# A transformer backbone on one core: retrieval inside the products stage, four gathered blocks in the first layer

## Chip, core and metric

The kernel runs on one core of one Trainium2 chip. The metric is the time of one execution on the device in microseconds; the number of a kernel is the median of its runs. The core's engines are TensorE (PE for matmuls, PEld for its weight loads), VectorE (DVE), ScalarE (ACT), GpSimd (POOL) and SyncE (SP). SP only issues DMAs here; POOL issues DMAs, the indirect ones among them, and computes a little.

## What is computed

Two layers over 256 context and 512 latent tokens of width 1024, all in float32: norm, a mixer of three head groups, norm, and a retrieval feed-forward. The change touches the last part alone:

```python
def peer_ffn(h, wq, subkeys, u_tab, v_tab):
    def block(hb):
        q = (hb @ wq).reshape(PEER_BLOCK, PEER_HEADS, 2, PEER_DK // 2)
        s = jnp.einsum('thpd,hpnd->thpn', q, subkeys)
        top_s, top_i = lax.top_k(s, PEER_TOPK)
...
        best_s, pos = lax.top_k(cand_s, PEER_TOPK)
        idx = jnp.take_along_axis(cand_i, pos, axis=-1)
        g = jax.nn.softmax(best_s, axis=-1)
        a = jax.nn.gelu(jnp.einsum('td,thkd->thk', hb, u_tab[idx]), approximate=False)
        return jnp.einsum('thk,thkd->td', g * a, v_tab[idx])
```

Each token picks 16 of 16384 experts for each of 8 heads, so 128 experts, weighs gelu(u_e . h) with a softmax over the scores, and sums the rows v_e with these weights. The first layer does it for all six blocks of 128 tokens, the last one for the four latent blocks.

## The kernel before

Tokens are handled in passes of two blocks (256 tokens). The experts lie in 128 tiles of 128 experts, each 1024 columns of u and 1024 of v. There are two ways to do a pass.

A **dense pass** computes every expert for every token. Its stages are: norm (`norm`, `hP` is the normalized input, transposed, `hS` its split into a high and a low part); retrieval (queries on TensorE at L994, scores at L979, top-16 lists on VectorE in `head_lists` and `positions`, L1546 to L1633, and `look_up`, L1641; POOL multiplies comparison masks by indices in its `products`, L514); gate build, in which 64 groups of one-hot matrices (VectorE L2036) are multiplied (TensorE L1057) into a gate matrix `G` of 128 x 256 per partition; the dense stage; and the residual additions. For each tile the dense stage splits the fp32 weights into a high part (ScalarE copies, L1391 for u and L1407 for v) and a low part (VectorE subtractions, L2050 and L2102). TensorE does 24 matmuls for u (`up`, L1080) and 12 for v (`down`, L1095). Gelu (L1400), gating (VectorE L2093) and the split of the gated activations (L1403, L2096) stand between.

A **gathered pass** needs u for all experts, but v only for the chosen ones. Its products stage (`up_gathered`, L1031; splits L1325 and L2010; gelu L1333) runs the 24 matmuls a tile and stores the activations of all experts and tokens to DRAM (`hx`, POOL L553). Later POOL gathers from there, for each of the 128 slots of a block, one activation per token (`take_activations`, L521), and one row of v per token (`take_row`, L534, 512 KB each). VectorE multiplies the activations by the gates (L2066) and adds each row with its weight to a sum (`add_row`, L2081). So 128 activations and 128 rows belong to each block of 128 tokens. These gathers are put into the dense stages of later passes: `row_plan` deals the rows to the tiles, over eight row buffers that lie where used-up parts of `G` were; POOL waits for `gfull` (tile done) or `acc_done` (row added) before it fills one.

The program is fixed in order on each engine. `first_block(l)` is 0 in layer 0 and 2 in layer 1. The first pass is gathered, the rest are dense:

```python
def dense_passes(layer):
    return range(first_block(layer) + 2, NB, 2)
def gathered_in(layer, b0):
    n = len(dense_passes(layer))
    at = (b0 - first_block(layer) - 2) // 2
    return [tb for tb in range(2) if tb * n // 2 == at]
```

So layer 0 has one gathered and two dense passes, each dense stage carrying one gathered block (128 rows); layer 1 has one gathered and one dense pass, whose dense stage carries two (256 rows). Of a block's activations POOL takes 24 (`EARLY`) during the retrieval, 72 more (up to `BUILT` = 96) during the gate build, and the others in the dense stage. Each stage ends when four engines have drained (`stage_end`, L334 to L338); nothing of the next one begins before. SP streams tiles into four slots of `ring`, in order.

## Time and profile before

| | us |
|---|---|
| median of 3 runs (lowest, highest) | 6110.79 (6107.43, 6113.71) |
| the profiled execution | 6092.9 |
| its span | 6091.3 |
| TensorE busy, of the span | 4993.3 (82%) |
| VectorE busy | 3734.6 (61%) |
| ScalarE busy | 2246.2 (37%) |
| POOL busy | 1864.8 (31%) |
| granted clock, mean | 0.922 |

Durations below come from the profiled execution; a difference found there is applied to the median of the runs. The stretches named below are stages, cut where the last of the four engines has ended its drain. "Gathers" are POOL's indirect DMAs: what is shown as their busy time is the time in which POOL issues them, not the transfer. The granted clock is a share of TensorE's full 2.4 GHz; 0.5 is 1.2 GHz.

### The profile page before, as it was taken

The numbers are of one execution on the slowest core, as the hardware profiler recorded it, in microseconds if no ns is written. First come the engines' busy times: TensorE is split into PE (matmuls) and PEld (weight loads), VectorE is DVE, ScalarE is ACT, GpSimd is POOL, SyncE is SP. The second block draws the span as 40 slices with busy tenths as digits, with TensorE's granted clock in tenths as the row PEclk, the third lists the DMA queues.
The fourth block names the chain that finished last, engine by engine and source line by source line (L and its number), as shares of the span: only waits on it lengthen the run. The fifth ranks groups of instructions, "written<-read, shape, count | busy, mean of one in ns | idle before, by whom it ended". The sixth has DMA issues, their size and how long they took to land. (4 is left out here: it accounts for less than half of the span.)

```text
span 6091.3 us, 89841 instructions
## 1 busy us (share of the span) xinstructions
PE 4993.3 (82%) x30378; PEld 4310.4 (71%) x30378; DVE 3734.6 (61%) x6968; ACT 2246.2 (37%) x4072; POOL 1864.8 (31%) x1610
## 2 busy tenths in 40 slices
PE   8879787698479999838999976697759983898996
PEld 4546676698469999737999944476649973777785
DVE  1662544643755888775688826615374457588897
ACT  1220431344274444345444412204114435543443
POOL 0000030111361444165144300001211116487773
PEclk9889998899799999979999987799979997999998
DMA  3221022465116889403688821110227740489996
GB/s 130 97 83 42 18 66 94 161 228 195 55 55 212 310 319 349 163 13 126 238 318 319 320 84 58 60 42 26 75 80 230 228 155 7 153 337 344 344 356 268
DMA packets 231149, 1029.26 MB, mean 169 GB/s; under 512 B 45248, under 2 KB 45376, under 8 KB 165856
## 3 DMA queue, kind: packets, MB, share of 16 engines
q1 hardware_dynamic: 109440, 662.75, 31.0%
q0 software_dynamic: 121568, 364.86, 16.1%
q8 instruction: 60, 0.98, 0.1%
q14 instruction: 81, 0.66, 0.0%
HBM read 981.03 MB, written 46.43 MB: 169 GB/s over the span
## 5 line engine op out<-in xcount | busy, mean ns | idle before, releaser
L1080 PEld LDWEIGHTS PS<-hS,wS 128*128 128x128 f32 x9216 | 1165.1, 193 | 113.6 <-issue 57.3
L1080 PE MATMUL PS<-hS,wS 128*128 128x256 f32 x9216 | 1182.5, 284 | 73.9 <-ACT wS L1391 50.3
L1095 PE MATMUL PS<-wS,gS_ 128*128 128x512 f32 x4608 | 1132.5, 394 | 37.9 <-ACT wS L1407 25.4
L534 POOL DMA_INDIRECT arena<-in_experts,arena x512 | 810.2, 1582 | 910.7 <-DVE arena L2081 614.7
L1095 PEld LDWEIGHTS PS<-wS,gS_ 128*128 128x128 f32 x4608 | 839.1, 189 | 222.5 <-DVE gS_ L2096 31.4
L1031 PE MATMUL PS<-hS,wS 128*128 128x256 f32 x6144 | 742.3, 284 | 102.3 <-ACT wS L1325 102.3
L1031 PEld LDWEIGHTS PS<-hS,wS 128*128 128x128 f32 x6144 | 741.9, 193 | 102.6 <-issue 102.6
L521 POOL DMA_INDIRECT arena<-hx,arena x512 | 637.5, 1245 | 290.5 <-issue 142.5
L2081 DVE SCALAR_TENSOR_TENSOR arena<-arena 128x1024 f32<-128x1024 f32 x508 | 652.0, 1284 | 19.1 <-DMA arena<-in_experts,arena 14.3
L2050 DVE TENSOR_TENSOR wS<-ring,wS 128x1024 fp32r<-128x1024 f32 x384 | 468.5, 1220 | 199.0 <-ACT wS L1391 193.2
L1391 ACT ACTIVATE wS<-ring 128x1024 fp32r<-128x1024 f32 x384 | 407.2, 1060 | 482.8 <-PE PS L1080 421.3
L2010 DVE TENSOR_TENSOR wS<-ring,wS 128x1024 fp32r<-128x1024 f32 x256 | 313.4, 1225 | 425.1 <-ACT wS L1325 425.1
L2102 DVE TENSOR_TENSOR wS<-ring,wS 128x1024 fp32r<-128x1024 f32 x384 | 470.4, 1225 | 110.2 <-ACT wS L1407 106.2
L1403 ACT ACTIVATE gS_<-arena 128x256 fp32r<-128x256 f32 x384 | 160.4, 418 | 778.9 <-DVE arena L2093 745.3
L1407 ACT ACTIVATE wS<-ring 128x1024 fp32r<-128x1024 f32 x384 | 400.7, 1044 | 5.5 <-remote 3.6
L994 PE MATMUL PS<-arena,ring 128*128 128x256 f32 x1280 | 301.8, 392 | 44.6 <-DVEq L337 30.7
L553 POOL DMA_DIRECT2D hx<-arena x256 | 138.1, 539 | 603.9 <-ACT arena L1333 603.6
L994 PEld LDWEIGHTS PS<-arena,ring 128*128 128x128 f32 x1280 | 244.9, 196 | 91.2 <-issue 58.8
L1057 PE MATMUL PS<-wS,arena 128*128 128x128 f32 x1536 | 226.4, 292 | 101.0 <-issue 85.7
L719 PE MATMUL PS<-ring,arena 128*128 128x256 f32 x1152 | 255.9, 384 | 44.6 <-DVEq L337 41.6
L1325 ACT ACTIVATE wS<-ring 128x1024 fp32r<-128x1024 f32 x256 | 269.1, 1052 | 61.7 <-DVEq L337 55.2
L1057 PEld LDWEIGHTS PS<-wS,arena 128*128 128x128 f32 x1536 | 191.0, 196 | 137.0 <-issue 135.1
(294 smaller groups left out, 6008.2 us busy)
## 6 DMA issues: line engine op xcount, KB each, us to landing
ring<-in_experts SPq DMA_DIRECT2D x384, 1024.0 KB
ring<-in_experts SPq DMA_DIRECT2D x256, 512.0 KB
ring<-in_wcat SPq DMA_DIRECT2D x80, 1024.0 KB
ring<-in_wq SPq DMA_DIRECT2D x40, 1024.0 KB
hx<-arena POOLq DMA_DIRECT2D x256, 128.0 KB, 4.3
arena<-xs POOLq DMA_DIRECT2D x34, 512.0 KB, 6.6
arena<-in_rpb POOLq DMA_DIRECT2D x96, 128.0 KB, 2.6
xs<-arena POOLq DMA_DIRECT2D x20, 512.0 KB, 2.9
```

The costliest lines, as they stand in the source:

```text
L521: pool.indirect_dma_start(out=aX[n][:, k:k + 1], out_offset=None, in_=hx, in_offset=bass.IndirectOffsetOnAxis(ap=eidx[:, tb, k:k + 1], axis=0)
L534: pool.indirect_dma_start(out=vX[:, j, :], out_offset=None, in_=d["experts"].rearrange("l c p (h f) -> (l c p h) f", h=2), in_offset=bass. ...
L994: mm = pe.matmul(bank[n % 4][:, 0:PASS], w[:, m, k, :], hP[:, k, :], start=(k == 0), stop=(k == KD - 1))
L1031: mm = pe.matmul(bank[c % 2][:, 0:PASS], u[:, k, :], hS[:, h, k, :], start=(part == 0 and k == 0), stop=(part == 2 and k == KD - 1))
L1057: mm = pe.matmul(bank[4 + g][:, q * P:(q + 1) * P], oneA[g % 2][:, q, :], oneB[g][:, q, :].bitcast(F32), start=True, stop=True)
L1080: mm = pe.matmul(bank[c % 2][:, 0:PASS], u[:, k, :], hS[:, h, k, :], start=(part == 0 and k == 0), stop=(part == 2 and k == KD - 1))
L1095: mm = pe.matmul(bank[4 + 2 * tb + h], gS_[:, 2 * (c % 2) + g, tb * P:(tb + 1) * P], wS[:, 2 + v, 512 * h:512 * h + 512], start=(start and ...
L1391: act.activation(wS[:, 0, :], ring[:, sl, 0:D], ACT.Copy).then_inc(s["u_hi"], 1)
L1407: act.activation(wS[:, 2, :], ring[:, c, D:2 * D], ACT.Copy).then_inc(s["v_hi"], 1)
L2050: dve.tensor_tensor(wS[:, 1, :], ring[:, c % SLOTS, 0:D], wS[:, 0, :].bitcast(F32), ALU.subtract).then_inc(s["u_lo"], 1)
L2081: op = dve.scalar_tensor_tensor(out=yX[n], in0=vX[:, j, :], scalar=aX[n][:, k:k + 1], in1=yX[n], op0=ALU.mult, op1=ALU.add)
L2102: dve.tensor_tensor(wS[:, 3, :], ring[:, c % SLOTS, D:2 * D], wS[:, 2, :].bitcast(F32), ALU.subtract).then_inc(s["slot_free"], 1)
```

## The change

Layer 0 now has two gathered passes (blocks 0 and 1, 2 and 3) and one dense pass (4 and 5); layer 1 keeps one and one. Norm and retrieval of the following pass run inside the products stage of a gathered pass: after five tiles VectorE takes the variance, TensorE transposes the rows after eight tiles, the queries run in one block after 16 tiles (`MEET` x 4), and the rest of the retrieval on VectorE is cut into steps by `yield`, one step per tile (0.6 in the second products stage). Between two steps the generator can ask to be left alone until a given tile (`yield pause`, tile 65; ScalarE's exponentials stand after tile 64). In the second products stage of layer 0, POOL gathers all 128 activations and rows of block 0 and 64 (`FEW`) activations of block 1; VectorE adds the rows to `yU`, over six buffers, and POOL stores the sum to DRAM (`ys`) at the end, as it does the indices of blocks 2 and 3 (`ix`). The dense stage of layer 0 then carries blocks 1, 2 and 3 (384 rows), that of layer 1 blocks 2 and 3 (256 rows). `EARLY` is no longer used: nothing is gathered in a retrieval; the gate build takes 80 activations at most (`BUILT`), in layer 0 the 64 that block 1 still lacks. The last stores of a dense stage cover up to six blocks. The activations of a products stage are stored by SP instead of POOL, each after the load of the same slot's next tile. The subkeys are loaded once a layer. The split of `hP` into `hS` moves to the end of the products stage, since `hS` is in use until then.

```diff
-def dense_passes(layer):
-    return range(first_block(layer) + 2, NB, 2)
-def gathered_in(layer, b0):
-    n = len(dense_passes(layer))
-    at = (b0 - first_block(layer) - 2) // 2
-    return [tb for tb in range(2) if tb * n // 2 == at]
+def gathered_passes(layer):
+    return range(first_block(layer), NB - 2, 2)
+def beside_products(layer):
+    return [0] if layer < DEPTH - 1 else []
+def beside_dense(layer):
+    return [b for b in range(first_block(layer), NB - 2) if b not in beside_products(layer)]
...
     due, free = [], [8 + 4 * j for j in range(bufs)]
-    step = (total - 18) / (PK - 7 - free[2]) if blocks > 1 else total / (PK - 1 - free[-1])
-    start = free[0] + lead if blocks > 1 else free[-1]
+    step = (total - 18) / (PK - 7 - free[2])
...
+            def products(l, f):
...
+                def load(i, sl, queries):
+                    sp.wait_ge(s["slot_free"], i * SLOTS + (base + queries + sl - SLOTS + 1))
+                    sp.dma_start(ring[:, sl, 0:D], d["experts"][l][bass.ds(i * SLOTS + sl, 1), :, 0:D].rearrange("o p f -> p (o f)")
+                                 ).then_inc(w_ready[sl], 16)
+                def store(i, sl):
+                    sp.wait_ge(s["xgelu_done"], i * SLOTS + (q * PK + sl + 1))
+                    sp.dma_start(to[bass.ds(i * (SLOTS * P * PASS) + sl * P * PASS, P * PASS), :]
+                                 .rearrange("(p t) o -> p (t o)", t=PASS), hX[:, sl, :]).then_inc(hx_out[sl], 16)
...
+                with sp.Fori(1, MEET) as i:
+                    for sl in range(SLOTS):
+                        load(i, sl, 0)
+                        store(i - 1, sl)
+                for j in range(WQ_TILES):
+                    sp.wait_ge(s["slot_free"], base + MEET * SLOTS + j - SLOTS + 1)
+                    sp.dma_start(ring[:, j % SLOTS, :], d["wq"][l][j]).then_inc(w_ready[j % SLOTS], 16)
+                with sp.Fori(MEET, PK // SLOTS) as i:
+                    for sl in range(SLOTS):
+                        load(i, sl, WQ_TILES)
+                        store(i - 1, sl)
...
-                stream(d["experts"][l], PK, D)
-                for _ in dense_passes(l):
-                    stream(d["wq"][l], WQ_TILES)
-                    stream(d["experts"][l], PK)
+                for f in gathered_passes(l):
+                    products(l, f)
+                stream(d["experts"][l], PK)
...
+                late = beside_dense(l)
+                ahead = FEW if early else 0
                 load_pass(f0)
                 load_keys()
                 pool.wait_ge(s["x_stored"], 16 * stored)
...
+                products(0)
+                products(1)
+                end(f"topk{l}{f0}x")
+                for f in gathered_passes(l):
+                    second = f > f0
...
+                    for tb in range(2):
+                        pool.dma_start(gx[l, f + tb], sels[tb][:, 2, :]).then_inc(s["gx_out"], 16)
+                    if f + 4 < NB:
+                        pool.wait_ge(s["xn_ready"], t["normed"])
+                        load_pass(f + 4)
+                    if not second:
+                        products(0)
+                        products(1)
...
+                        rows0 = t.get("rows", 0)
+                        take_activations(3, f0, range(32))
+                        pool.wait_ge(s["xn_ready"], t["normed"])
+                        products(0)
+                        pool.wait_ge(s["s_done"], 8 * (t["pass"] + 1))
+                        for r in range(P):
+                            if r == SECOND_HALF:
+                                products(1)
+                            if r >= len(vU):
+                                pool.wait_ge(s["acc_done"], rows0 + r - len(vU) + 1)
+                            take_row(vU[r % len(vU)], r % len(vU), vA[:, 0], r)
+                            if r < P - 32:
+                                take_activations(3, f0, [r + 32])
+                            if r >= P - FEW:
+                                take_activations(0, f0 + 1, [r - (P - FEW)])
+                        t["rows"] = rows0 + P
+                        pool.wait_ge(s["ix_out"], 32)
+                        pool.wait_ge(s["acc_done"], t["rows"])
+                        pool.dma_start(ys, yU).then_inc(s["y_out"], 16)
+                        pool.wait_ge(s["y_out"], 16)
...
+                b0 = NB - 2
+                dn = t.get("dense", 0)
+                built = min(P, ahead + BUILT)
+                take_activations(0, late[0], range(ahead, built))
+                end(f"gbuild{l}{b0}")
...
+                due, buf, prev, use, seen, free = row_plan(len(late), NV)
+                rest = [(n, k) for n in range(len(late)) for k in range(built if n == 0 else 0, P)]
...
+                order = [(b, k) for b in late for k in range(P)]
+                rows0 = t.get("rows", 0)
+                for r, (b, k) in enumerate(order):
+                    while later and len(rest) - len(later) <= head + r * (len(rest) - head) // (len(order) - 56):
...
+                    norm(2)
+                    with pe.Fori(2, MEET) as i:
+                        for c in range(SLOTS):
+                            up_gathered(i, c, 0)
+                    t["tiles"] = base + MEET * SLOTS
+                    queries()
+                    with pe.Fori(MEET, PK // SLOTS) as i:
+                        for c in range(SLOTS):
+                            up_gathered(i, c, WQ_TILES)
...
+                    act.wait_ge(s["xp_in"], 32 * (t["pass"] + 1))
+                    norm_scales([f + 2, f + 3], xl, xp)
+                    for c in range(SLOTS):
+                        step_gathered(1, c, 0)
+                    norm_columns([f + 2, f + 3], 1, hP)
+                    with act.Fori(2, MEET - 1) as i:
+                        for c in range(SLOTS):
+                            step_gathered(i, c, 0)
+                    for c in range(SLOTS):
+                        step_gathered(MEET - 1, c, 0, last=(c == SLOTS - 1))
+                    queries()
+                    high_gathered(MEET, 0, WQ_TILES)
+                    with act.Fori(MEET, GATES) as i:
+                        for c in range(SLOTS):
+                            step_gathered(i, c, WQ_TILES)
+                    gates()
+                    with act.Fori(GATES, PK // SLOTS - 1) as i:
+                        for c in range(SLOTS):
+                            step_gathered(i, c, WQ_TILES)
+                    for c in range(SLOTS):
+                        step_gathered(PK // SLOTS - 1, c, WQ_TILES, last=(c == SLOTS - 1))
+                    high_of_h()
+                    t["tiles"] += PK + WQ_TILES
+                    t["products"] = t.get("products", 0) + 1
+                    end(f"up{l}{f}")
+                for b0 in (NB - 2,):
...
                 for h in range(HEADS):
-                    head_lists(h, 8 * ps_ + h + 1)
+                    yield from head_lists(h, 8 * ps_ + h + 1)
                     if h == HALF - 1:
-                        positions(0, 2 * ps_ + 1)
+                        yield from positions(0, 2 * ps_ + 1)
+                    if h == HALF:
+                        yield -1
...
                 dve.wait_ge(s["gexp"], 2 * ps_ + 2)
-                positions(1, 2 * ps_ + 2)
+                yield 0
+                yield from positions(1, 2 * ps_ + 2)
+                yield 0
...
+                yield pause
                 dve.wait_ge(s["gready"], 2 * ps_ + 2)
+                dve.wait_ge(s["gx_out"], stored)
...
+                    xb = q * PK
+                    steps = retrieve(t["pass"], 32 * (q + 1), 4 * GATES + 1)
...
+                    def some_steps(c):
+                        taken["steps"] += 0.6 if second else 1.0
+                        while taken["steps"] >= 1 and taken["from"] <= c:
+                            taken["steps"] -= 1
+                            taken["from"] = next(steps, 0)
+                    def early_row():
+                        k = taken["rows"]
+                        taken["rows"] = k + 1
+                        if k % 32 == 0:
+                            weigh(3, k // 32, t["gates"])
+                        add_row(3, yU, vU[k % len(vU)], k % len(vU), k)
...
+                    for c in range(5):
+                        low_gathered(c)
+                    norm_variance([f + 2, f + 3])
+                    low_gathered(5)
+                    for i in range(2):
+                        norm_rows(i, xl, xp)
+                    for c in range(6, 9):
+                        low_gathered(c)
+                    for i in range(2):
+                        norm_columns(i, f + 2 + i, 1, hP)
+                    t["norm"] += 2
+                    for c in range(9, MEET * SLOTS):
+                        low_gathered(c)
+                    while next(steps) >= 0:
+                        pass
+                    for c in range(MEET * SLOTS, PK):
+                        low_gathered(c)
+                        some_steps(c)
+                        while second and taken["rows"] < min(P, (c - MEET * SLOTS - 1) * P // (PK - 4 - MEET * SLOTS)):
+                            early_row()
+                    for _ in steps:
+                        pass
+                    t["pass"] += 1
+                    if f + 4 < NB:
+                        indices(False)
+                    else:
...
+                    late = beside_dense(l)
+                    due, buf, prev, use, seen, free = row_plan(len(late), NV)
+                    order = [(n, k) for n in range(len(late)) for k in range(P)]
```

## Rows read from the trace of the kernel before

**Rows 1.** Windows: us, busy us (count) of PE, PEld, DVE, ACT, POOL; clock; DMA share; GB/s
```profile
1117.00:3524.80 2407.80, 2110.24 (x13996) 1936.22 (x13996) 1654.76 (x2616) 1123.50 (x2009) 879.64 (x678) 0.95 0.60 216
4560.70:6061.70 1501.00, 1284.49 (x8534) 1163.70 (x8534) 1058.41 (x1506) 645.65 (x1133) 777.46 (x663) 0.95 0.68 244
1117.00:1496.10 379.10, 371.06 (x3072) 370.89 (x3072) 156.71 (x128) 174.86 (x257) 71.80 (x133) 0.99 0.71 233
995.60:1117.00 121.40, 67.21 (x320) 56.88 (x320) 101.95 (x524) 11.42 (x26) 15.94 (x6) 0.78 0.15 52
1496.10:1511.70 15.60, 3.53 (x16) 3.28 (x16) 6.61 (x12) 10.07 (x17) 0.00 (x0) 0.61 0.00 0
1496.10:1651.60 155.50, 72.19 (x342) 60.94 (x342) 108.17 (x530) 21.50 (x43) 38.85 (x30) 0.73 0.16 55
1651.60:1772.90 121.30, 75.70 (x512) 63.84 (x512) 78.15 (x64) 105.88 (x320) 93.43 (x72) 0.92 0.01 0
1772.90:2499.50 726.60, 722.29 (x4608) 658.44 (x4608) 555.33 (x645) 347.01 (x513) 271.49 (x169) 1.00 0.77 283
2499.50:2510.40 10.90, 0.00 (x0) 0.00 (x0) 7.34 (x6) 0.01 (x1) 1.67 (x3) 0.63 0.56 229
5217.30:6048.20 830.90, 765.81 (x4608) 668.17 (x4608) 705.57 (x777) 343.46 (x513) 571.28 (x424) 0.99 0.87 322
6048.20:6061.70 13.50, 0.00 (x0) 0.00 (x0) 9.70 (x8) 0.00 (x0) 2.20 (x4) 0.63 0.39 155
1660.00:1756.00 96.00, 67.23 (x466) 56.40 (x467) 71.07 (x58) 96.00 (x293) 78.04 (x59) 1.00 0.01 0
5414.80:5865.30 450.50, 413.03 (x2479) 358.59 (x2478) 401.86 (x436) 183.07 (x275) 356.39 (x275) 0.99 0.93 345
5900.00:6000.00 100.00, 92.94 (x568) 80.92 (x567) 90.93 (x101) 41.85 (x63) 63.68 (x42) 1.00 0.98 383
```

**Rows 2.** Groups by line in the dense stage of layer 1: busy, mean ns | idle before
```profile
L534 POOL DMA_INDIRECT arena<-in_experts,arena x256 | 369.3, 1443 | 162.1 <-DVE arena L2081 95.8 <-issue 51.8 <-DVE arena L2078 14.5
L2081 DVE SCALAR_TENSOR_TENSOR arena<-arena 128x1024 f32<-128x1024 f32 x254 | 327.3, 1289 | 18.8 <-DMA arena<-in_experts,arena 14.3 <-issue 1.4 <-DVE arena L2066 0.4
L521 POOL DMA_INDIRECT arena<-hx,arena x160 | 197.6, 1235 | 71.2 <-issue 46.3 <-DVE arena L2093 24.9
```

**Rows 3.** Timeline of the same stage, POOL and then VectorE: start us, us
```profile
5414.81 1.99 POOL L534 DMA_INDIRECT arena<-in_experts,arena  x1 [0.30 <-issue]
...
5446.34 0.95 POOL L521 DMA_INDIRECT arena<-hx,arena  x1 [0.30 <-issue]
5447.60 2.01 POOL L534 DMA_INDIRECT arena<-in_experts,arena  x1 [0.30 <-issue]
5449.91 2.36 POOL L534 DMA_INDIRECT arena<-in_experts,arena  x1 [0.30 <-issue]
...
5446.39 1.28 DVE L2081 SCALAR_TENSOR_TENSOR arena<-arena 128x1024 f32<-128x1024 f32 x1
5447.58 1.22 DVE L2102 TENSOR_TENSOR wS<-ring,wS 128x1024 fp32r<-128x1024 f32 x1
5449.91 1.22 DVE L2050 TENSOR_TENSOR wS<-ring,wS 128x1024 fp32r<-128x1024 f32 x1
```

**Rows 4.** Timeline of POOL in the first gate build: its last gather
```profile
1766.03 0.94 POOL L521 DMA_INDIRECT arena<-hx,arena  x1 [0.30 <-issue]
```

**Rows 5.** Timeline of the first retrieval: VectorE, VectorE, TensorE's last scores, VectorE
```profile
1010.79 0.87 DVE L1554 MAX8 arena<-arena 128x8 f32<-128x128 f32 x4 [15.26 <-ACT arena L1301]
...
1064.90 0.87 DVE L1554 MAX8 arena<-arena 128x8 f32<-128x128 f32 x4
...
1065.95 1.15 PE L979 MATMUL PS<-arena 128*128 x8 [0.65 <-ACT arena L1306]
...
1106.04 9.09 DVE L1641 TENSOR_REDUCE arena<-arena 128x64 f32<-128x1024 f32 x8
```

**Rows 6.** Timeline of TensorE at the start of the dense stage of layer 1
```profile
5218.55 4.92 PE L1080 MATMUL PS<-hS,wS 128*128 128x256 f32 x24 [14.01 <-ACT wS L1391]
```

571 lines of the change are left out of this document (300 added, 271 removed).

## The prediction

> **What bounds the kernel now.** I read four views in this order. First the drains that close each stage (L337, 41 per engine) as cuts, and the windows between them: the feed-forward part takes 2407.8 us in layer 0 and 1501.0 in layer 1 [rows 1]. In layer 0 that is one products stage (379.1), and then twice: norm with retrieval (155.5, of which the norm 15.6), gate build (121.3), dense stage (726.6) and residuals (10.9). Layer 1 has it once, with a dense stage of 830.9 that carries 256 gathered rows instead of 128. The products stage and the 128-row dense stage are TensorE's: it is busy 371.06 of 379.1 and 722.29 of 726.6 us. The retrieval isn't: TensorE works 67.21 of 121.4 us, the rest is VectorE alone.
>
> Second, the groups of the 256-row dense stage [rows 2]: POOL's queue holds 256 row gathers and 160 gathers of activations. From 5414.8 (row 40) to 5865.3 us (row 200) it issued 275 of them [rows 1], 1.638 us each, with almost no wait: there POOL's queue is full, and TensorE drops to 92%.
>
> Third, the timeline of POOL against VectorE [rows 3]. An indirect DMA takes 0.95 us beside a row addition (L2081) and 2.01 to 2.36 beside a weight split (a TENSOR_TENSOR, L2050 or L2102); 0.30 us of issue follows each. So a gather costs 1.25 us, and in that stretch (2479 matmuls at 36 a tile: 68.9 tiles of 6.54 us with 4.0 gathers each) the splits and gate products add the rest of a tile, 6.54 - 4.0 x 1.25, about 1.55 us. This share goes by tile, not by gather: my main choice below.
>
> Fourth, the gate build [rows 1, 4]: 72 gathers, the last at 1766.03, after it 6.9 us until the stage ends. POOL ends that stage.
>
> **The change, term by term.** Layer 0 loses a whole dense pass (norm and retrieval 155.5, build 121.3, dense 726.6, residuals 10.9) and gets a second products stage with its rows; the one dense stage left carries 384 rows. In both layers the norm and retrieval of the next pass move into the products stages.
>
> *Products stage with a retrieval.* 379.1 stays, as TensorE-bound. The queries run in one block after tile 16. The TensorE part of a retrieval lasts from 995.6 to 1067.1 [rows 5], 71.5 us, in part at the low clock (0.78 in the stage); now the engine arrives busy. VectorE does five heads and the first positions meanwhile: from 1010.79 to 1064.90 it did just those [rows 5], so they hide. I take 70 with the restart (bounds 65 and 75). Norm: between 3.5 (its transposes alone) and 15.6 (the stage now) [rows 1]; ScalarE stops for squares and two table loads while only one tile is ready, so 10. The rest of the retrieval is dealt out, one step per tile; VectorE is busy 156.71 of 379.1 us, 1.7 us per tile free, and a step is about 1 us. But the first generator pauses until tile 65 with its allowance piling up, so the tail comes at once: the eight reductions of 9.09 us and 2.5 ahead of them [rows 5], 11.5 us, minus about 3.5 of slack: 8 (0 to 11.5); ScalarE's exponentials, put after tile 64, fall beside it. Indices and the split of h at the end overlap the last stores: 2. Sum 379 + 70 + 10 + 8 + 2 = 469; 471 in layer 1 with the transposes of the selections. The store of activations moves from POOL to SP, behind the load of the same slot of the next group; a load then waits for the gelu of a tile whose slot was freed at about the same moment, with three tiles (9 us) of prefetch: nothing, and 2 us a group at worst would show as more. The keys load once a layer, and the rows of the next pass by POOL before its products: nothing, they hid and hide.
>
> *Second products stage (layer 0).* POOL takes 32 activations, waits for the normalized rows and the first half of VectorE's comparisons, and then, with all row gathers queued behind, for the scores of the eighth head: 16 tiles x 2.96 = 47, norm 10, queries 67: 124 us. Then 128 rows and 96 + 64 activations: 288 gathers. At 1.25 each 360, plus 112 tiles with one split each, 0.6 (1.55 x 1.22 / 3.28, the split's share of VectorE's two-input work): 67; 430 with rounding, products 8, last tiles, store of the sum and its landing 15. 577 us. VectorE takes each row in order and stands ahead of the split of the next tile, so TensorE goes at POOL's pace, 4.0 us a tile. VectorE's own sum is 157 + 128 x 1.29 + 102 + 12 = 436 [rows 1, 2], TensorE's 379 + 72 = 451: both under it. Bounds: 507 (1.25 flat) and 619 (1.64 flat).
>
> *Gate build.* Layer 0: 64 gathers instead of 72; those at the end, with VectorE done, cost 0.94 + 0.30 [rows 4], so 10 less: 111. Layer 1: 80, so 131.
>
> *Dense stage with 384 rows.* The plan deals 43 rows by tile 30 and 3.49 a tile after; activations come 240 over the first 328 rows. In today's 256-row stage the 40th row gather went out at 5414.81, 197.5 us in [rows 3]; POOL was already full, so the same here. Then 288 rows and 211 activations to row 328: 499 x 1.25 = 624, plus 82 tiles x 1.55 = 127: 751, at 9.1 us a tile. The last 16 tiles carry rows only: POOL needs 5.9 us, VectorE more: 6.34 us a tile today (568 matmuls in 100 us, 5900 to 6000 [rows 1]) at 2.27 rows, plus 1.22 rows x 1.28 = 7.9; 16 x 7.9 = 126. Sum 197 + 751 + 126 = 1074. Bounds: VectorE's pace throughout (tiles 30 to 128 at 7.9) 971, and 1.638 a gather 1141. The DMA engines: today 0.87 x 830.9 = 723 us of work; 128 rows more were 0.87 x 830.9 - 0.77 x 726.6 = 163; so 886 of 1074 [rows 1]: not the bound.
>
> *Rest.* Layer 1's dense stage has 16 more gathers while POOL is full: 851 (831 to 857). Residuals with four gathered blocks: 10.9 + 3 x 2.4 (VectorE 9.70 against 7.34 us for one more [rows 1]) = 18. First norm and retrieval stay.
>
> Layer 0: 469 + 577 + 111 + 1074 + 18 = 2249, from 2407.8: -159. Layer 1: 471 + 131 + 851 + 13.5 = 1466.5, from 1501.0: -34.5. Together -193 on 6092.9: 5900 for a profiled run. The median of the runs, 6110.8, stands 17.9 above; so 5918.
>
> **A rule against it.** The row additions took 0.95 us of a gather beside them, though both their big inputs lie in SBUF [rows 3]. The Trainium skill (SBUF — State Buffer, Who interferes with whom) says that a VectorE instruction with two SBUF inputs contends with a GpSimd instruction that reads SBUF. The trace agrees for the splits and not for the additions; by the rule each addition too would hold POOL back. That is the first rival.
>
> **Rivals.**
> 1. *Additions hold POOL back once gathers are dense* (the slower side). Place: second products stage and the 384-row stage. Price as for splits, 0.48 of their time: 0.6 us x 128 and x 288 = 250. 5918 + 250 = 6168. It turns the sign from 0.46 us an addition on. Against: the 0.95 in a stretch where POOL is full. 0.03.
> 2. *The clock falls in the POOL-paced stretches.* 24 matmuls took 4.92 us at half clock [rows 6] and 371.06 / 128 = 2.90 at full. At worst all doubles: 98 tiles x 11.3 instead of 9.1 and 7.9, and 112 tiles x 5.8 instead of 4.0: 436, so up to 6354; half of it already turns the sign. Against: in the gate build TensorE was 70% busy in short pieces and the granted clock was 1.00 for 96 us; the 256-row stage had 0.99 at 92%. For: at 9.1 us a tile it is 62% busy. The Trainium skill (TensorE: Matmul & The Clock Gate, HAM oscillation — how this bites in real kernels) tells of loops whose wait in every tile drops the clock. 0.05.
> 3. *VectorE's queue doesn't hide the dealt steps.* What lay behind the fifth head, 1064.9 to 1117 = 52 us, comes back in three stages, less the 8 counted for each: +132, 6050. For: a split waits behind a step on an engine that works in order. Against: the split is needed only for the last third of a tile's matmuls. 0.12.
> 4. *The slow share goes by gather:* 1.64 flat. 384-row stage +67, second products stage +42, build +3: 6030. 0.12.
> 5. *POOL is less disturbed, 1.25 flat:* VectorE bounds the dense stage (971) and the products stage takes 507: -173, 5745. 0.06.
>
> **Numbers.** My forecast has 0.62; its own bounds (the products stage with rows 545 to 600, the 384-row stage 1045 to 1105, 3 us either way for three more stages) give 5848 to 5981. Rivals 3 and 4 lie at 6050 and 6030, so the range goes to 6065; below to 5835, short of rival 5. Left out are rivals 1, 2, 5 (0.14) and tails. 0.2% is 12 us, about what a measurement here can tell from no change. Faster: rivals 3 to 5 and the forecast, 0.92, less 0.02 for tails: 0.90. Same 0.03, slower 0.07.
>
> **What would show it.** Products stages near 469, 577, 471 us; POOL's queue without waits from tile 20 to row 328 of the 384-row stage, at 1.5 us a gather; there TensorE near 62% and its clock at 1.0; gate builds of 111 and 131. Wrong, if gathers take well over 1 us beside a row addition (rival 1), if the clock stands at half for long stretches (2), if TensorE waits for the splits in the tiles after 16 (3), or if the period of a gather is 1.64 at the longer tile (4).

## The result

Over nine runs of the changed kernel and ten of the kernel before on the same chip the medians are 6072.2 and 6113.6 us. One of the nine took 6185.3 us at a lower granted clock (0.897, the others 0.904 to 0.912); without such slow runs the ratio is 0.9923 (0.9913 to 0.9933): 0.8% faster where 3.2% was forecast, and above the range. The changed kernel's profiled execution took 6032.6 us, against 6092.9 before: -60 where -193 was forecast. It stands 39.6 us below the median of the runs, where the forecast took over 17.9 from the kernel before: of the 154 us by which the median is too high, 133 lie in stages shown below and 22 in this difference; in which stage the other executions are longer, no trace shows.

The windows of the changed kernel, cut at its drains (columns as in [rows 1]):

```profile
1124.30:1603.10 478.80, 450.78 (x3408) 437.05 (x3408) 263.26 (x664) 236.64 (x332) 18.22 (x10) 0.97 0.61 192
1603.10:2254.60 651.50, 509.61 (x3414) 478.15 (x3414) 418.10 (x791) 234.99 (x331) 403.51 (x332) 0.88 0.74 249
2254.60:2372.00 117.40, 80.19 (x512) 68.58 (x512) 78.33 (x64) 107.82 (x320) 84.21 (x64) 0.92 0.05 18
2372.00:3490.40 1118.40, 836.27 (x4608) 710.25 (x4608) 871.20 (x908) 340.88 (x512) 783.54 (x654) 0.91 0.84 305
4538.30:5018.00 479.70, 450.80 (x3414) 437.12 (x3414) 262.64 (x658) 236.76 (x332) 17.16 (x8) 0.97 0.60 190
5018.00:5149.90 131.90, 75.43 (x512) 63.65 (x512) 78.14 (x64) 105.87 (x320) 101.05 (x80) 0.90 0.08 26
5149.90:5987.40 837.50, 768.29 (x4608) 669.63 (x4608) 706.19 (x776) 343.08 (x512) 579.26 (x440) 0.98 0.86 320
```

In order: the products stage of layer 0 (forecast 469), the second one (577), gate build (111), the stage with 384 rows (1074); then layer 1's products stage (471), build (131) and dense stage (851). Residuals took the forecast 18 and 13.5. Two stages hold most of the miss: the second products stage, +74.5, and the 384-row stage, +44. The two other products stages add 10 and 9, the build 6, and layer 1's dense stage gives back 13.5. Layer 0's part went from 2407.8 to 2384.7, layer 1's from 1501.0 to 1462.5. The first retrieval also ended 7 us later than before (1124.3 for 1117.0), outside both.

**Second products stage.** The timeline of POOL, its first row gather and its last gather:

```profile
1750.05 0.97 POOL L570 DMA_INDIRECT arena<-in_experts,arena  x1 [4.99 <-PE PS L1053]
...
2228.62 0.94 POOL L564 DMA_INDIRECT arena<-hx,arena  x1 [0.30 <-issue]
```

and its groups between them (busy, mean ns | idle before):

```profile
L564 POOL DMA_INDIRECT arena<-hx,arena x160 | 192.4, 1203 | 48.9 <-issue 48.9
L570 POOL DMA_INDIRECT arena<-in_experts,arena x128 | 159.3, 1244 | 79.2 <-DVE arena L2172 39.7 <-issue 34.5 <-PE PS L1053 5.0
```

The 288 gathers took 192.4 + 159.3 + 48.9 + 34.5 = 435 us, 1.51 each; the forecast was 427 to 430. So the pace of the queue was right, and what was missing stands around it. The first row gather goes out 147.0 us into the stage (forecast 124: +23). POOL then waits 39.7 us for row additions (forecast none: +40, less 3 for the products, which take 4.7 and not 8). From the last gather's end to the stage's end it is 25 us (forecast 15: +10).

**384-row stage.** Row 40 goes out after 191.5 us (forecast 197), row 328 after 782.3 more (751), and 144.6 us remain (126):

```profile
2563.51 0.94 POOL L570 DMA_INDIRECT arena<-in_experts,arena  x1 [0.30 <-issue]
...
3345.79 1.79 POOL L570 DMA_INDIRECT arena<-in_experts,arena  x1 [0.30 <-issue]
```

**Table loads.** ScalarE's groups in the first products stage: each of the 15 turns of its last loop begins with a table for its copies and then loads one for the gelu. The kernel before had no such loads in its loop.

```profile
L1440 ACT ACT_TABLE_LOAD x17 | 21.8, 1283 | 0.3
L1432 ACT ACT_TABLE_LOAD x15 | 19.2, 1283 | 1.1
```

**Stalls with nothing missing on record.** ScalarE's largest wait in the 384-row stage that is for no engine (us in total, times, longest):

```profile
ACT wS L1515 <- remote: 164.9, 31, 18.3
```

and the longest of these on the timeline:

```profile
3117.91 1.06 ACT L1531 ACTIVATE wS<-ring 128x1024 fp32r<-128x1024 f32 x1 [1.81 <-issue]
...
3132.68 0.95 POOL L564 DMA_INDIRECT arena<-hx,arena  x1 [0.30 <-issue]
3137.22 1.06 ACT L1515 ACTIVATE wS<-ring 128x1024 fp32r<-128x1024 f32 x1 [18.25 <-remote]
```

"Remote" is a wait whose releaser the profile does not find. L1515 splits the next tile's u. It waits for the tile's landing and for TensorE's last u matmuls; these ended at 3118.5, and the last recorded increment of the tile's semaphore is at 3109.9. Still ScalarE begins at 3137.22, some 4 us after POOL's last gather, when the DMA queues have just run empty (DMA share 0.80 from 3130 to 3135, 0.06 from 3135 to 3140). I took this at first for a weight tile that lands late; the experiments say otherwise.

### The profile page after: what moved, and what is told of

The parts are those of the page before. It is cut to its first block and busy times, and to the rows that moved or that the text cites. A ratio compares the mean times of both kernels' runs of the same rounds, so it can differ in the third digit from the quotient of the medians.

```text
span 6030.9 us, 84643 instructions
## 1 busy us (share of the span) xinstructions
PE 4772.8 (79%) x28324; PEld 4077.3 (68%) x28324; DVE 3723.6 (62%) x6790; ACT 2083.1 (35%) x3589; POOL 2202.2 (37%) x1871
## 5 line engine op out<-in xcount | busy, mean ns | idle before, releaser
L1104 PE MATMUL PS<-hS,wS 128*128 128x256 f32 x9216 | 1210.7, 294 | 273.2 <-ACT wS L1432 160.1
L570 POOL DMA_INDIRECT arena<-in_experts,arena x768 | 1000.3, 1302 | 461.6 <-DVE arena L2172 233.1
L564 POOL DMA_INDIRECT arena<-hx,arena x768 | 922.0, 1200 | 539.3 <-DVEq L349 251.7
L2172 DVE SCALAR_TENSOR_TENSOR arena<-arena 128x1024 f32<-128x1024 f32 x762 | 981.6, 1288 | 126.4 <-DMA arena<-in_experts,arena 89.8
L1168 PE MATMUL PS<-hS,wS 128*128 128x256 f32 x6144 | 849.1, 294 | 232.7 <-ACT wS L1515 117.9
L1183 PE MATMUL PS<-wS,gS_ 128*128 128x512 f32 x3072 | 801.0, 408 | 139.8 <-DVE wS L2308 47.3
L2195 DVE TENSOR_TENSOR wS<-ring,wS 128x1024 fp32r<-128x1024 f32 x384 | 469.4, 1224 | 540.6 <-ACT wS L1432 485.3
L1183 PEld LDWEIGHTS PS<-wS,gS_ 128*128 128x128 f32 x3072 | 567.5, 194 | 310.3 <-issue 70.2
L1432 ACT ACTIVATE wS<-ring 128x1024 fp32r<-128x1024 f32 x384 | 403.6, 1052 | 63.2 <-DVEq L349 55.2
L2274 DVE TENSOR_TENSOR wS<-ring,wS 128x1024 fp32r<-128x1024 f32 x256 | 312.0, 1219 | 171.3 <-ACT wS L1515 153.6
L1515 ACT ACTIVATE wS<-ring 128x1024 fp32r<-128x1024 f32 x256 | 270.5, 1057 | 343.9 <-remote 209.0
L1440 ACT ACTIVATE arena<-PS 128x256 f32<-128x256 f32 x384 | 147.1, 383 | 667.5 <-PE PS L1104 514.0
L2308 DVE TENSOR_TENSOR wS<-ring,wS 128x1024 fp32r<-128x1024 f32 x256 | 313.4, 1224 | 27.7 <-ACT wS L1531 18.9
L796 PEld LDWEIGHTS PS<-ring,arena 128*128 128x128 f32 x1152 | 221.2, 193 | 79.4 <-DVEq L349 41.7
```

The costliest lines, as they stand in the source:

```text
L564: pool.indirect_dma_start(out=aX[n][:, k:k + 1], out_offset=None, in_=src, in_offset=bass.IndirectOffsetOnAxis(ap=at[:, k:k + 1], axis=0)) ...
L570: pool.indirect_dma_start(out=dst, out_offset=None, in_=d["experts"].rearrange("l c p (h f) -> (l c p h) f", h=2), in_offset=bass.Indirect ...
L796: mm = pe.matmul(bank[n % 4][:, 0:TW], hT[:, k, part * P:(part + 1) * P], w[:, k, :], start=(k == 0), stop=(k == KD - 1))
L1104: mm = pe.matmul(bank[6 + c % 2][:, 0:PASS], u[:, k, :], hS[:, h, k, :], start=(part == 0 and k == 0), stop=(part == 2 and k == KD - 1))
L1168: mm = pe.matmul(bank[c % 2][:, 0:PASS], u[:, k, :], hS[:, h, k, :], start=(part == 0 and k == 0), stop=(part == 2 and k == KD - 1))
L1183: mm = pe.matmul(bank[4 + 2 * tb + h], gS_[:, 2 * (c % 2) + g, tb * P:(tb + 1) * P], wS[:, 2 + v, 512 * h:512 * h + 512], start=(start and ...
```

## The experiments

All ratios are to the kernel before, measured beside each run on its own chip (medians of before there: 6113.0, 6087.6, 6110.3, 6104.5). Runs 2 to 5, 12, 14 and 15 are one profiled execution each, the others four to ten executions; stage times are of the profiled one.

### 1. Table loads out of the loop

```diff
                     gates()
-                    with act.Fori(GATES, PK // SLOTS - 1) as i:
+                    for c in range(SLOTS):
+                        step_gathered(GATES, c, WQ_TILES)
+                    with act.Fori(GATES + 1, PK // SLOTS - 1) as i:
```

> Edit: the first four tiles behind the gates' exponentials stand ahead of ScalarE's loop over the last tiles, so that the loop body no longer begins with a table that it does not need; the other 30 table loads of 1283 ns in each of the three products stages should be gone. Nothing of the computation changes. Theory A (transfers on SyncE's queue land late beside the gathers; the table loads lie in slack): products 1 stages 479 and 480 us lose 3 to 5 us each, the second products stage (651.5 us) at most 8, the whole about 12 us: about 6060. Theory B (ScalarE, with 38.5 us of loads a stage, is what stretches the second products stage): that stage falls by 25 to 38 us, the whole by 30 to 50 us: 6020 to 6040.

Measured: 0.9879 (0.9862 to 0.9895), median 6035.8. Its windows, first products stage and second:

```profile
1124.20:1598.90 474.70, 447.02 (x3408) 436.14 (x3408) 263.31 (x664) 199.26 (x303) 18.22 (x10) 0.97 0.61 194
1598.90:2255.50 656.60, 507.63 (x3414) 477.88 (x3414) 416.38 (x791) 198.02 (x302) 402.71 (x332) 0.86 0.73 247
```

ScalarE loses 29 table loads and 37 us a stage, the stage 4.1 (layer 1: 475.0 for 479.7, -4.7), as theory A has it; the second products stage gains nothing. The median lies in theory B's range all the same: in the profiled execution most of the gain comes from the 384-row stage, 1101.8 for 1118.4, whose code is the same. Such stages differ from execution to execution along with ScalarE's stalls (below).

### 2 to 4. Bytes, activations, rows

Run 2 narrows each row gather to 128 columns; run 3 replaces the second products stage's gathers of activations by six plain transfers; run 4 takes one row there instead of 128, and paces the activations by the tiles.

```diff
-                    pool.indirect_dma_start(out=dst, out_offset=None,
-                                            in_=...rearrange("l c p (h f) -> (l c p h) f", h=2),
+                    pool.indirect_dma_start(out=dst[:, 0:P], out_offset=None,
+                                            in_=...rearrange("l c p (h f) -> (l c p h) f", h=16),
```
```diff
-                        take_activations(3, f0, range(32))
+                        plain_activations(3, f0, range(32))
...
-                                take_activations(3, f0, [r + 32])
+                                plain_activations(3, f0, [r + 32])
```
```diff
-                            take_row(vU[r % len(vU)], r % len(vU), vA[:, 0], r)
+                            pool.wait_ge(s["xgelu_done"], q * PK + MEET * SLOTS + 1 + r * (PK - 4 - MEET * SLOTS) // P)
+                            if r == 0:
+                                take_row(vU[0], 0, vA[:, 0], 0)
```

> Leaves out 7/8 of the data: each row gather moves 128 of its 1024 columns; the same number of gathers, descriptors, additions and waits. Theory A1 (it is the bytes of the row gathers that delay the weight tiles and the stores): the second products stage falls from 651.5 to 500 to 530 us, the stage with 384 rows from 1118 to 1040 to 1075, the one with 256 rows from 837 to about 800. Theory A2 (it is the issuing of gathers one behind the other, whatever they move): the second products stage stays over 620, the 384-row stage over 1095. Theory C (the clock falls because TensorE, VectorE and GpSimd work together): the same as A2, with the granted clock unchanged.

> Leaves out the gathering of the activations in the second products stage (192 gathers of 4 bytes a partition): six plain transfers of already selected numbers stand in their place; the 128 rows are gathered and added as before. Theory A2 (gathers one behind the other): the stage falls from 651.5 to under 600 us, and above all the tiles 4 to 8, which took 25.8 us more than a bare stretch, fall to about 7 us more, since the 32 gathers in a row are gone; GpSimd, 128 gathers instead of 320, is no longer full. Theory A1 (bytes of the rows): only the tiles 4 to 8 change, the stage stays over 625. The 384-row stage is the same either way (1118 +- 10).

> Leaves out 127 of the 128 rows in the second products stage (their gathers and their additions); the 192 gathers of activations stay and are paced by the tiles. Theory A1 (bytes): the stage falls from 651.5 to 510 to 540 us. Theory A2 (gathers in a row, whatever they move): to 560 to 600, the cost at tiles 4 to 8 (25.8 us) untouched. Theory D (VectorE's 128 additions of about 1.2 us, 150 us in a stage where VectorE also halves each tile and compares, are the bound): to 500 to 520 with VectorE's waits grown by about 120 us, and here the run without bytes (narrow rows) would have stayed high.

Measured: the second products stage of each of the three, then the 384-row stage of run 2.

```profile
1598.70:2253.10 654.40, 505.70 (x3414) 472.17 (x3414) 416.34 (x790) 234.59 (x331) 394.64 (x332) 0.87 0.50 158
```
```profile
1602.70:2109.80 507.10, 457.05 (x3414) 437.59 (x3414) 413.86 (x791) 238.39 (x331) 216.09 (x146) 0.97 0.86 322
```
```profile
1605.90:2127.60 521.70, 456.62 (x3414) 439.96 (x3414) 264.84 (x663) 234.87 (x331) 225.98 (x205) 0.95 0.57 185
```
```profile
2363.70:3441.20 1077.50, 807.85 (x4608) 682.26 (x4608) 871.10 (x908) 337.59 (x512) 768.33 (x654) 0.94 0.44 153
```

Bytes do nothing in the second products stage (654), which speaks against theory A1 there; in the 384-row stage they are worth some 20 us (1077 against 1096 to 1103 in runs 1, 3 and 4). Either half of the gathers, taken out alone, brings the products stage near the 479 us of the stage without gathers: 507 with VectorE at its full 414 us (against theory D, too), 522 with 192 activations. So it is the number of GpSimd's gathers that makes 651. With no gathers beside the norm, the first row gather of run 3 went out at 126.3 us (forecast 124): the 32 gathers ahead, which I had costed at nothing, are 21 of the +23. In the nine other executions with all the gathers it went out at 147 to 161 us, and the stage took 647 to 678.

### 5. Who is late, the landing or ScalarE

```diff
                         if count == PK:
+                            sp.wait_ge(w_ready[(sl - 1) % SLOTS], i * 16 + 16 * (base // SLOTS + (sl > 0)))
+                            sp.nop().then_inc(s["w_seen"], 1)
...
-                        act.wait_ge(w_ready[sl], (i + c // SLOTS) * 16 + 16 * (t0 // SLOTS + 1))
+                        act.wait_ge(s["w_seen"], i * SLOTS + ((PK + 1) * t.get("dense", 0) + c + 2))
```

> Nothing of the computation changes. In the dense stages SyncE waits for each weight tile's landing and tells ScalarE by a semaphore of its own; ScalarE no longer waits for a DMA there. In the changed kernel ScalarE stood still in 18 places of the 384-row stage (over 3 us each, 137.8 us in all) although the last recorded increment of everything it waited for was 3 to 18 us old. Theory V (the landing becomes visible late to the engine that waits for it): SyncE's record shows the stalls now, it passes its waits late, and ScalarE has none that are not explained by SyncE; the stage stays 1090 to 1120. Theory I (it is ScalarE itself that gets its instructions late): SyncE passes in time, and ScalarE still stands still for 40 to 140 us with SyncE's increment long there. Theory W (ScalarE's stalls are waits for other engines that the record misses): as theory I, but they come without gathers in flight too.

Measured: the 384-row stage 1107.8. Waits in it of SyncE for the landings, and of ScalarE, which here waits for engines alone:

```profile
SPq L377 <- DMA ring<-in_experts: 7.4, 7, 1.4
...
ACT wS L1521 <- remote: 89.0, 16, 15.8
```

SyncE waited 7.4 us in all, 1.4 at the longest, and once 6.2 for the stage's last tile: the tiles land in time. ScalarE stood still for 89 us all the same, once from 3133.3 to 3146.5 although SyncE had told it of the tile at 3135.2. Theory V is dead: the stalls are not waits for a landing. Nor do they come without dense gathers (theory W): in the two 128-row stages of the overlap alone (run 7) and in those of the kernel before, ScalarE has no "remote" wait at all.

### 6. A shallower queue

```diff
-                            if r >= len(vU):
-                                pool.wait_ge(s["acc_done"], rows0 + r - len(vU) + 1)
+                            if r >= 3:
+                                pool.wait_ge(s["acc_done"], rows0 + r - 3 + 1)
...
-                        pool.wait_ge(s["acc_done"], rows0 + prev[r] + 1)
+                        pool.wait_ge(s["acc_done"], rows0 + max(prev[r], r - 4) + 1)
```

> Nothing of the computation changes. At most 3 row gathers are in flight or waiting for their addition in the second products stage (6 before) and at most 4 in the dense stages (8 before). Theory Q (what lies queued in the DMA rings behind GpSimd's run-ahead holds others up): the places where ScalarE stands still with all its inputs there (137.8 us in the 384-row stage, 47.5 in the second products stage) nearly vanish, the 384-row stage falls from 1118 to 1040 to 1080, the second products stage from 651 to 600 to 630. Theory R (a shallow queue exposes the landing of a row, about 4 to 6 us, to VectorE): both stages rise, 1150 and more, and 670 and more. Theory N (depth does not matter, only the number of gathers): within 15 us of the changed kernel in each.

Measured: 0.9917 (0.9900 to 0.9934). The second products stage 647.3, the 384-row stage 1121.2, and ScalarE's waits in the latter:

```profile
ACT wS L1515 <- remote: 20.0, 7, 9.3
```

Theory Q has the stalls right (20 us for 165) and the times wrong; both stages are within 5 us of the changed kernel's, which is theory N. Inside the 384-row stage two things cancel: from row 40 to row 328 it took 766.6 us for 782.3, as in the runs with few stalls, and the last 56 rows took 159.9 for 144.6. In the second products stage the "remote" waits of ScalarE fell from 140 to 73 us and the stage by 4 only; GpSimd's waits for additions were 34.0 us there, with three rows ahead, for 39.7 with six. Layer 1's stage took 862.5, at the upper end of the 833 to 864 of the others with whole rows.

### 7 to 11. The overlap alone, and the form of the splits

The overlap alone (run 7): `gathered_passes` gives one pass in both layers, no block goes beside products, and the second dense pass of layer 0 has its norm and retrieval in stages of their own again (run 8 adds the edit of run 1):

```diff
-    return range(first_block(layer), NB - 2, 2)
+    return range(first_block(layer), first_block(layer) + 2, 2)
...
-                for b0 in (NB - 2,):
+                for b0 in dense_passes(l):
```

> One part of the change alone: norm and retrieval of the next pass run in the products stage, in both layers; layer 0 keeps two gathered blocks and two dense passes, the second with a norm and a retrieval of its own, as before. No gather runs in a products stage, and each dense stage of layer 0 carries 128 rows. From the stages: layer 0 gets 479 for 379.1 + 155.5 (saves 55.6) and a gate build of 128 for 121.3; layer 1 saves 38.5 as in the changed kernel (1462.5 for 1501.0). Sum -88: the profiled run 6005, the median about 6023. The theory that the swap of a dense pass for gathered blocks is what did not pay says that this is faster than the changed kernel (6072) by 40 to 60 us. The rival, that the woven products stages are what costs (479 where 469 was forecast), says that this is no better than 6060.

> The same with four tiles taken out ahead of ScalarE's last loop, so that the 30 table loads a products stage are gone, as in the first run of this study, where the two undisturbed products stages fell from 479 and 480 to 475 us each. Two such stages here: -8 to -9 us against the run without it, 6015. If the fall of 36 us in the first run's median (6072 to 6036) came from the table loads and not from how the second products stage and the 384-row stage happened to run, then here too it would be over 15.

Measured: 0.9880 (0.9863 to 0.9896) and 0.9853 (0.9837 to 0.9870), medians 6014.9 and 6004.1 beside 6087.6. The overlap alone, products stage, first and second dense stage of layer 0, and its whole part:

```profile
1121.80:1601.60 479.80, 452.39 (x3414) 438.61 (x3414) 262.56 (x659) 236.72 (x332) 17.14 (x8) 0.97 0.59 190
...
1733.90:2459.90 726.00, 722.27 (x4608) 658.46 (x4608) 555.16 (x644) 345.71 (x512) 294.92 (x185) 1.00 0.76 283
...
2746.80:3473.80 727.00, 722.68 (x4608) 658.76 (x4608) 555.14 (x645) 347.03 (x513) 270.33 (x166) 1.00 0.75 280
1121.80:3484.80 2363.00, 2121.57 (x13996) 1945.49 (x13996) 1651.90 (x2617) 1162.92 (x2040) 819.98 (x547) 0.96 0.61 219
```

Layer 0's part is 2363.0, with the four gathered blocks it is 2384.7: that half of the change costs 22 us, where it was forecast to gain. The ratios say the same: 0.9880 and 0.9923 are 26 us apart, less than the 40 to 60 expected, and with the loads out of the loop in both 0.9853 and 0.9879 are 16 apart; the profiled executions of that pair differ by 3 in layer 0 (2359.5 and 2362.8). So the exchange costs something between nothing and 26 us, and all of the gain is the overlap's. The table loads brought 11 us here (6014.9 to 6004.1), 8 to 9 expected.

The form of the splits (runs 9 to 11), in the changed kernel, with the edit of run 1 besides, and in the overlap alone (the gate products likewise):

```diff
-                        dve.tensor_tensor(wS[:, 1, :], ring[:, c % SLOTS, 0:D], wS[:, 0, :].bitcast(F32), ALU.subtract
+                        dve.scalar_tensor_tensor(out=wS[:, 1, :], in0=ring[:, c % SLOTS, 0:D], scalar=1.0,
+                                                 in1=wS[:, 0, :].bitcast(F32), op0=ALU.mult, op1=ALU.subtract
```

> Nothing of the computation changes. The weight splits and the two gate products of a tile (VectorE TENSOR_TENSOR, 1.22 and 0.42 us) are written as SCALAR_TENSOR_TENSOR with a factor of 1.0, the form that the row additions have. An indirect DMA of GpSimd took 0.94 us beside a row addition and about 2 us beside a split, in the changed kernel 1.52 us a gather with its issue on the mean of 640 in the 384-row stage. Theory F (the form of VectorE's instruction holds GpSimd back): the period falls to 1.25 to 1.30 us, the 384-row stage from 1118 to 980 to 1040, the second products stage from 651 to 570 to 600, the 256-row stage from 837 to 780 to 810; the median from 6072 to 5860 to 5920. Theory B (GpSimd's gathers are held back by something else that goes with the splits, or two inputs in SBUF do it in either form): the period stays 1.5 or more, the median 6070 to 6090, a little up as the longer form takes 1.28 us for 1.22.

> The run before with, besides, the four tiles ahead of ScalarE's last loop that take the 30 table loads out of each products stage. Theory F: 8 to 15 us under the run before, about 5870. Theory B: as in the first run of the study, about 6040.

> Layer 0 with two gathered blocks and two dense passes (no gather in a products stage), the table loads out of the loop, and the splits in the form of the row additions. Theory F: only the 256-row stage of layer 1 gains (836 to 780 to 810, as GpSimd paces it), the 128-row stages are TensorE's and stay 726, the gate builds stay: 25 to 55 us under 6004 on the chip that had before at 6088. With cheap gathers the four gathered blocks are then the better plan: this one should be slower than the two runs ahead of it by 60 us or more. Theory B: 6004 to 6015, and this stays the fastest of the three.

Measured: 0.9923 (0.9889 to 0.9957), 0.9926 (0.9884 to 0.9967) and 0.9850 (0.9783 to 0.9916). Theory F is dead: the form does not matter. The timeline of the first of them, and then of the changed kernel, shows what does:

```profile
2899.56 1.28 DVE L2172 SCALAR_TENSOR_TENSOR arena<-arena 128x1024 f32<-128x1024 f32 x1
2899.84 1.80 POOL L570 DMA_INDIRECT arena<-in_experts,arena  x1 [0.30 <-issue]
...
2903.20 1.00 POOL L570 DMA_INDIRECT arena<-in_experts,arena  x1 [0.30 <-issue]
2903.31 1.22 DVE L2312 SCALAR_TENSOR_TENSOR wS<-ring,wS 128x1024 fp32r<-128x1024 f32 x1
```
```profile
3107.36 2.67 DVE L2172 SCALAR_TENSOR_TENSOR arena<-arena 128x1024 f32<-128x1024 f32 x2
3107.65 1.82 POOL L564 DMA_INDIRECT arena<-hx,arena  x1 [0.30 <-issue]
...
3111.15 0.94 POOL L570 DMA_INDIRECT arena<-in_experts,arena  x1 [0.30 <-issue]
3111.16 2.67 DVE L2172 SCALAR_TENSOR_TENSOR arena<-arena 128x1024 f32<-128x1024 f32 x2
```

A gather that begins 0.3 us into a row addition takes 1.8 us: it waits for the addition's end, 1.0 us later, and then needs 0.8 more. One that begins just ahead of a split or an addition takes 0.94 to 1.00. The 453 gathers from 2600 to 3300 us of the changed kernel, sorted by how long VectorE's running instruction still had to go when they began: 62 with none running took 0.94 us on average, 121 with less than 0.2 us left 0.95, 119 with 0.2 to 0.4 left 1.12, and 64 with 0.8 to 1.0 left 1.79. So additions hold GpSimd back as splits do, and rows 3 showed 0.95 beside an addition because that gather (5446.34) began 0.05 us ahead of it.

Together these 453 gathers took 105 us more than 0.94 each: 83 us at gathers that began during an addition, 14 during a gate product, 8 during a split. In the kernel before, from 5414.8 to 5865.3, it was 98 us over 275 gathers, 35 in additions and 57 in splits. Per gather that begins in an addition it is 0.29 us in both. With the splits in the other form it was 106 us over 454 gathers. Why it is no more is argued and not shown: the two engines could fall into step, 1.25 us a gather against 1.28 an addition, until a split or a gate product breaks it.

The Trainium skill (SBUF — State Buffer, Who interferes with whom) states such a lock: whoever issues first has the shared port pair for the whole instruction, and the order of issue decides, not the kind of operation. It also tells of a probe in which a `tensor_tensor` did not stall DMAs; here gathers beside the splits, which are that operation, took up to 2.36 us [rows 3], and the measurement decides. The trace agrees with the lock for the gathers; the other way round it shows no delay, as the changed kernel's 762 additions took 1.288 us on average, the 372 of them that began while a gather ran 1.282, and those before 1.289 [rows 2].

### 12 to 15. What the second products stage pays for

First the 32 gathers moved behind the norm, beside the queries:

```diff
-                        take_activations(3, f0, range(32))
                         pool.wait_ge(s["xn_ready"], t["normed"])
+                        take_activations(3, f0, range(32))
```

> Nothing of the computation changes. In the second products stage GpSimd issues its 32 gathers of activations after the normalized rows are ready, beside the queries, and not beside the norm. The tiles 4 to 8 took 25.8 us more than a bare stretch there, 7 in the products stages without gathers, and in the run without gathered activations the first row gather came 21 us earlier. Theory S (the norm's chain over three engines is what gathers one behind the other hurt, the queries have slack on their weights): the first row gather comes 15 to 21 us earlier, the stage falls from 651 to 678 (as measured in the runs so far) to 630 to 650. Theory T (they cost the same wherever they stand, as GpSimd has to wait 47 us for them anyway): the same lengthening shows in the queries, the first row gather stays at 147 us into the stage.

Measured in this run, run 12: the stage 654.5, the first row gather at 152.3 us. From the split of tile 4 to that of tile 8 ScalarE needs 16.9 us (36.6 in the changed kernel, 16.9 in run 3), but from tile 8 to tile 12 it needs 25.3 (12.8), and from there over the queries to tile 16 98.1 (83.5). Theory T: the delay goes wherever the gathers go. Run 13 is the same with the edit of run 1:

> The late 32 gathers and the four tiles ahead of ScalarE's last loop together, in the changed kernel: with theory S of the first of these runs 15 to 20 us under the run that had the four tiles alone (ratio 0.9879 to before, 6036), so a ratio of 0.985 to 0.9865, about level with the overlap alone (0.9853); with theory T 0.9879 again.

Measured: 0.9894 (0.9874 to 0.9914), so theory T again.

Then, run 14, the 64 early gathers for block 1 moved from the stage to the gate build:

```diff
-        FEW = 64
+        FEW = 0
...
-                built = min(P, ahead + BUILT)
+                built = P if early else BUILT
```

> Nothing of the computation changes. The 64 early gathers for block 1 leave the second products stage; the gate build takes all 128. Theory G (GpSimd's queue is the bound and each gather costs its 1.5 us wherever it stands): the second products stage falls by 64 x 1.52 = 97 us, to 554, the gate build rises by 64 x 1.3 = 83 to 195, the 384-row stage stays 1096 to 1118: sum -14. Rival (a full queue costs more than its gathers, in waits behind engines that stand still): the products stage falls by 110 to 140, the sum by 30 or more. Rival 2 (GpSimd is not the bound there): it falls by less than 60.

Measured: products stage, gate build, 384-row stage, and POOL's groups from the first row gather on.

```profile
1597.20:2184.60 587.40, 482.70 (x3414) 460.18 (x3414) 415.25 (x790) 236.14 (x331) 345.45 (x268) 0.91 0.79 278
2184.60:2378.40 193.80, 75.90 (x512) 64.09 (x512) 78.07 (x64) 106.15 (x320) 146.45 (x128) 0.76 0.03 6
2378.40:3478.10 1099.70, 847.84 (x4608) 716.93 (x4608) 871.15 (x908) 338.09 (x512) 812.73 (x654) 0.92 0.86 310
```
```profile
L570 POOL DMA_INDIRECT arena<-in_experts,arena x128 | 169.0, 1320 | 84.1 <-DVE arena L2172 50.6 <-issue 28.3 <-PE PS L1053 5.0
L564 POOL DMA_INDIRECT arena<-hx,arena x96 | 126.0, 1313 | 29.2 <-issue 29.2
```

The sum of the three is 1880.9 against 1887.3 in the changed kernel and 1867.9 in run 12: what leaves one stage comes back in the next, as with a queue that is the bound. The stage fell by 64, not 97: the pace rose from 1.51 to 1.57 us a gather (352.5 us for 224), the waits for additions by 11 us, and the two ends by 7. By itself 64 is hardly told from rival 2's "less than 60", as the stage varies from 647 to 678. A fixed share by tile, the forecast's rule, gives 224 x 1.25 + 67 = 347; the first rate by gather would have given 338. The lengthening itself speaks more clearly: beyond 0.94 us each the 224 gathers took 84 us, and the 288 of the changed kernel 81.

Last, run 15, ScalarE's dense stages without a loop:

```diff
-                    with act.Fori(1, PK // SLOTS - 1) as i:
+                    for i in range(1, PK // SLOTS - 1):
```

> Nothing of the computation changes. ScalarE's program for the dense stages is written out, 120 more tiles of about twelve instructions each in both layers, with no loop. The question is what holds ScalarE in the 384-row stage, where it stood still for 57 to 138 us in all, in pieces of 3 to 18 us, although each wait's last increment was long there, and SyncE had passed the same landing 11 us earlier. Theory I (instructions come late to ScalarE while gathers are dense, and the loop's branch is where it asks for them): the pieces change their pattern, they come at fixed distances or are gone, and the sum moves by more than 60 us. Theory S (its semaphore or register instructions are served late while gathers are dense): 40 to 140 us in pieces at the same instruction as now, the stage within 1096 to 1118.

Measured, once: 6005.5 beside 6104.5; the 384-row stage 1098.1, ScalarE's "remote" waits in it 47.6 us at the same two lines. The loop is not the cause.

**What goes with the stalls.** Eleven profiled executions had the same depth and full rows in the 384-row stage. Ordered by ScalarE's "remote" waits at the u split (in brackets), the stage took 1099.7 (17.0), 1098.1 (39.5), 1095.9 (49.7), 1103.0 (53.7), 1105.2 (54.0), 1102.7 (59.6), 1101.8 (60.0), 1107.8 (89.0), 1109.9 (115.6), 1118.4 (164.9) and 1130.4 us (220.6). Those under 61 us lie within 1096 to 1105 in no order; from there the stage grows, and the changed kernel's 165 go with some 17 us. That is an order, not an experiment: which of the two causes the other is not shown.

## Why the prediction missed

**Second products stage, 577 for 651.5: the failed step.** The forecast added up GpSimd's queue as if it never waited and as if the gathers ahead of it were free. Three things were costed at nothing or too low: the 32 gathers ahead of the rows (+23, of which run 3 shows 21 and which run 12 could only move), GpSimd's waits for additions (+40 before the smaller products; 29 to 54 in the nine other executions with all these gathers), and the end (+10). Why GpSimd waits is in part argued: VectorE works in order and stands behind splits that wait for ScalarE. A deeper queue need not be the remedy, as three rows ahead cost no more waits than six (run 6).

**The pace, 435 us for 288 gathers where 427 to 430 was forecast, was right by luck.** The rule that the slow share goes by tile holds (run 14). But the third step of the prediction charges it to the splits, 0.6 us each, and nothing to the additions. Of the 81 us by which these gathers are lengthened, 36 fall during the splits and 41 during the additions, 0.32 for each of the 112 splits and of the 128 additions. The sum came out near because the share had been read off a stretch in which additions held gathers back too.

**384-row stage, 1074 for 1118.4.** To row 40 it was near, 191.5 for 197. The middle took 782.3 for 751, and the same step failed there: POOL's queue was to have no waits, and it has

```profile
POOL arena L570 <- DVE arena L2172: 52.2, 23, 8.7
```

while its gathers alone are 730 us, 1.46 each for 1.5 forecast. TensorE was busy 71% of it at a clock of 0.90, for 62% and 1.0 forecast. Runs 1, 3 and 4 with the same code had 763 to 766 there; the excess over those, about 17 us, goes with ScalarE's stalls. The last 56 rows take 142 to 145 us in all of them, not 126; why was not tried. Bytes, which the forecast left out as hidden, are some 20 us of the whole.

**Products stages, 469 and 471 for 478.8 and 479.7.** Of 10 and 9 us, 4 to 5 are table loads that the forecast did not see: the loop's first instruction finds the gelu's table in place and asks for its own again. What the other 4 to 6 are was not tried.

**Layer 1's dense stage**, 851 forecast, took 837.5 here and 832.6 to 859.3 in other kernels with that stage unchanged or nearly so; the forecast lies inside. **Builds and residuals** came within 6.4 us; layer 0's build, 117.4 here, took 110.6 to 111.0 in eleven other executions, as forecast.

**Rivals.** The slower one, additions that hold gathers back, had its mechanism right and its price wrong: over the 288 rows of the 384-row stage's middle they lengthen gathers by 91 us, 0.32 a row for 0.6, and that is not on top, since the forecast's share by tile already held it (127 forecast; all lengthening there is 116). The clock did fall, to 0.88 and 0.91 over the two long stages. In the second products stage the tiles wholly or partly at half speed (34, cut at ScalarE's splits) took 6.7 us with 3.9 gathers in each and the 74 others 3.4 with 2.1, so 1.7 us a gather in both: this fits a queue that sets the time. In the middle of the 384-row stage it is 1.66 and 1.50, and whether the clock adds to the waits or falls because of them was not isolated. Steps that are not hidden are at most 6 us a stage. 1.64 flat does not fit 1.51 and 1.57.

**The exchange itself.** The forecast gave layer 0 -159 in all. Without the exchange the overlap alone gives -44.8 (2363.0), so the exchange was expected to gain about 100 more and cost 22 instead. What it removes is a norm, a retrieval, a build, a dense stage and residuals, 1014 us [rows 1]; what it puts in their place is a products stage of 651.5 and 392 more in the dense stage left, both at GpSimd's pace. The version with the overlap alone and no table loads in the loop has the best ratio of those run several times, 0.9853, and 0.9850 with the other form of the splits, which the intervals do not tell apart.

## What to carry to other kernels

When an engine's queue of small DMAs becomes the bound of a stage, its own sum is only the floor: add its waits for the consumer of those DMAs, here 29 to 54 us in a stretch of some 480, with six entries ahead and with three. Before one row of a trace is read as "this kind of instruction does not disturb", look at which of the two began first. A move that trades a stage at TensorE's full pace for one at GpSimd's pace needs a margin: a forecast gain of about 100 us came out here as a loss. Before adding a function to ScalarE ahead of a loop, look at which table the loop's first instruction needs and which its last one leaves.
